# Three memory attentions reordered, router products placed inside the output projection, expert sums moved behind the second chunk, and the first weight home freed in halves

**Trace summary.** The page is one execution under the profiler, slowest core; times in us unless marked ns, Lnnn a source line. Parts: engine busy times, 40 slices in busy tenths (PEclk is TensorE's granted clock), DMA queues, the critical chain, the costliest instruction groups (busy, mean ns, idle before and its releaser), DMA issues.

```text
span 2997.6 us, 44678 instructions
## 1 busy us (share of the span) xinstructions
PE 2888.3 (96%) x18678; PEld 2235.5 (75%) x18678; DVE 1331.7 (44%) x2547; ACT 604.2 (20%) x1256; POOL 9.9 (0%) x19
## 2 busy tenths in 40 slices
PE   8999999999999899999899999999999999999999
PEld 7988999868543343343344599987899999977999
DVE  5432896522212111211121476645566666653665
ACT  2220331221211111111111210134311110153210
POOL 0000000000000000000000000000000000000000
PEclk9999999999999999999999999999999999999999
DMA  6334544424899999999999744540444444531541
GB/s 234 141 113 145 193 169 169 144 109 169 353 432 432 433 430 432 432 431 432 431 431 431 335 169 169 206 166 29 163 169 168 176 169 169 211 113 62 192 169 71
DMA packets 37826, 718.85 MB, mean 240 GB/s; under 512 B 4172, under 2 KB 4300, under 8 KB 6304
## 3 DMA queue, kind: packets, MB, share of 16 engines
q1 hardware_dynamic: 35280, 705.73, 58.6%
q0 software_dynamic: 2384, 10.76, 1.0%
HBM read 715.34 MB, written 1.12 MB: 239 GB/s over the span
## 4 chain that ended last, share of the span: by engine, by line
PE 82%; DMA 12%; DVE 2%; ACT 2%; issue 1%; SPq 0%; POOL 0%; ACTq 0%; DVEq 0%
PE ps L603 64%; DMA sb_weights<-stream 12%; PE ps L1511 9%; PE ps L1531 4%; PE ps L1489 2%; PE ps L1449 2%; PE ps L934 1%; DVE sb_x L2505 1%; ACT sb_weights L1712 0%; PE ps L1477 0%; PE ps L885 0%; DVE sb_h L2256 0%; DVE sb_softmax_stats L2374 0%; ACT sb_squares L1793 0%; DVE sb_squares L2224 0%
## 5 line engine op out<-in xcount | busy, mean ns | idle before, releaser
L603 PE MATMUL ps<-sb_h,sb_weights 128*128 128x128 f32 (+1 forms) x3360 | 534.0, 314 | 16.3 <-DMA sb_weights<-stream 7.6
L603 PEld LDWEIGHTS ps<-sb_h,sb_weights 128*128 128x128 f32 x3360 | 478.8, 192 | 53.6 <-DVE sb_h L2256 11.6
L1511 PE MATMUL ps<-sb_weights,sb_k 128*64 128x512 f32 x1536 | 340.2, 595 | 16.7 <-DMA sb_weights<-stream 9.8
L2905 DVE TENSOR_TENSOR sb_v<-ps,sb_small 128x256 f32<-128x256 f32 x128 | 48.3, 419 | 676.0 <-PE ps L1477 676.0
L603 PE MATMUL ps<-sb_weights 128*128 128x256 f32 (+1 forms) x1744 | 302.0, 329 | 7.8 <-ACT sb_weights L1712 5.5
L603 PEld LDWEIGHTS ps<-sb_weights 128*128 128x128 f32 x1744 | 267.3, 191 | 34.6 <-issue 7.0
L1511 PEld LDWEIGHTS ps<-sb_weights,sb_k 128*64 128x64 f32 x1536 | 109.5, 137 | 216.7 <-issue 204.3
L603 PE MATMUL ps<-sb_v,sb_weights 128*128 128x128 f32 x2240 | 265.3, 275 | 0.0
L603 PEld LDWEIGHTS ps<-sb_v,sb_weights 128*128 128x128 f32 x2240 | 257.5, 192 | 0.0
L603 PE MATMUL ps<-sb_a,sb_weights 128*128 128x128 f32 (+1 forms) x1640 | 234.9, 300 | 1.1 <-DVE sb_a L2685 1.1
L603 PEld LDWEIGHTS ps<-sb_a,sb_weights 128*128 128x128 f32 x1640 | 216.5, 191 | 13.2 <-issue 3.5
(11 more groups left out here) (360 smaller groups left out, 3345.4 us busy)
## 6 DMA issues: line engine op xcount, KB each, us to landing
sb_weights<-stream SPq DMA_DIRECT2D x72, 4096.0 KB, 28.1
sb_weights<-stream SPq DMA_DIRECT2D x142, 2048.0 KB, 7.8
sb_a<-stream SPq DMA_DIRECT2D x24, 4096.0 KB, 27.7
sb_a<-mem POOLq DMA_DIRECT2D x3, 1024.0 KB, 13.9
sb_weights<-stream SPq DMA_DIRECT2D x2, 1024.0 KB, 7.3
sb_a<-tables POOLq DMA_DIRECT2D x1, 2048.0 KB, 14.2
sb_a<-tables POOLq DMA_DIRECT2D x1, 1536.0 KB, 12.5
sb_small<-small SPq DMA_DIRECT2D x1, 1305.5 KB, 13.6
```

Source lines behind the costliest of these rows:

```text
L603: ins = pe.matmul(out, lhsT, rhs, start=start, stop=stop, skip_group_check=skip)
L1511: ins = pe.matmul(ps[own[e], :], XG[:, k * PAIR + e * LOT:k * PAIR + (e + 1) * LOT], w[e](k * 512, 512), start=k == 0, stop=k == KT - 1)
L2905: ins = dve.tensor_tensor(by_lot(z, s), by_lot(PS[TURNED[c][0]][:, :], s), bias.unsqueeze(3).broadcast_to([P, 2, 2, LOT]), ALU.add)
```

**Timings so far.**

- time, median of three runs: 3003.11 us (2995.12 to 3004.02)
- span of the profiled execution: 2997.6 us
- TensorE (PE) busy: 2888.3 us, 96% of the span
- VectorE (DVE), ScalarE (ACT) busy: 1331.7 us (44%), 604.2 us (20%)
- read from HBM: 715.34 MB, 239 GB/s over the span
- memory traffic in the expert stage, slices of 75 us from 825 to 1650 us: 430 to 433 GB/s
- chain that ended last, by engine: PE 82%, DMA 12%, DVE 2%, ACT 2%, issue 1%

**Task.**

```python
def memory_cross_attention(h, m, w_q, w_kv, w_o):        # second block
    q = (h @ w_q).reshape(b, s, MEM_HEADS, MEM_HEAD_DIM)
    kv = m @ w_kv
    k = kv[..., :d].reshape(b, -1, MEM_HEADS, MEM_HEAD_DIM)
    v = kv[..., d:].reshape(b, -1, MEM_HEADS, MEM_HEAD_DIM)
    scores = jnp.einsum('bshd,bmhd->bhsm', q, k).astype(jnp.float32) / math.sqrt(MEM_HEAD_DIM)
    p = jax.nn.softmax(scores, axis=-1).astype(v.dtype)
    o = jnp.einsum('bhsm,bmhd->bshd', p, v).reshape(b, s, d)
    return o @ w_o

def moe_ffn(h, w_router, b_router, w1, b1, w2, b2):      # top 4 of 32 experts
    logits = (hf @ w_router + b_router).astype(jnp.float32)
    top_val, top_idx = lax.top_k(logits, TOP_K)
    gates = jax.nn.softmax(top_val, axis=-1)
...
    def expert_block(args):
        e, tok, g = args
        xb = hf[tok]
        gu = xb @ w1[e] + b1[e]
        gate = jnp.minimum(gu[:, :D_FF_2], SWIGLU_LIMIT)
        up = jnp.clip(gu[:, D_FF_2:], -SWIGLU_LIMIT, SWIGLU_LIMIT)
        act = (up + 1.0) * gate * jax.nn.sigmoid(SWIGLU_ALPHA * gate)
        return (act @ w2[e] + b2[e]) * g[:, None]
```

**Patch.** The order of TensorE's work in the memory attentions changes: two heads are turned one after the other, and the wait for a head's copied result is taken tile by tile inside the output projection. ScalarE gets its own order to match (`memory_softmax`). The router's products for a pair of tiles run inside the last part of the second block's output projection, as soon as the tiles are normalised, and the sum of squares for the factor follows them. The two tiles that were cleared by VectorE are cleared by GpSimd. The experts' sums (`spread`) move from behind the first chunk of a pair to behind the second, and the wait for the bias load goes with them. The first home is freed in halves at the start of the expert stage, and the last chunk of each two pairs is loaded in halves.

```diff
@@ -806,7 +806,7 @@
             def late_sums(name):
-                b = ring_bank((name, 0))
+                b = banks.begin(pe, (name, 0), 0) if name == "n_moe" else ring_bank((name, 0))
                 pe.wait_ge(sem("squares_summed"), LATE[name] + 1)
                 if name == "n_mix":
                     pe.wait_ge(sem("const_loaded"), 16)
@@ -1152,23 +1152,23 @@
                                      tr(h)[:, s * T:(s + 1) * T], s == 0, s == 1)
                     ins.then_inc(banks.filled[b], 1)
-                def onward(ks):
-                    for k in ks:
-                        banks.wait_emptied(pe, (name, "out", k * P // dh))
-                    if ks[0] == 0:
-                        for i in range(4):
-                            banks.begin(pe, (f"{name}_o", i), 4 + i)
+                def onward(ks, between=lambda i: None):
                     if ks[0] % 4 == 0:
                         weights[0] = next_chunk()
                     w, last = weights[0], ks[-1] == n_tiles - 1
                     order = [(k, 2 * i + m) for i in range(4) for k in ks for m in range(2)] if last else [
                         (k, m) for k in ks for m in range(KT)]
                     for k, m in order:
+                        if m == 0:
+                            banks.wait_emptied(pe, (name, "out", k * P // dh))
+                        if k == 0 and m % 2 == 0:
+                            banks.begin(pe, (f"{name}_o", m // 2), 4 + m // 2)
                         ins = mm(PS[4 + m // 2][:, (m % 2) * T:(m % 2 + 1) * T],
                                  w[:, (k % 4) * D + m * P:(k % 4) * D + (m + 1) * P], O_tiles[k],
                                  k == 0 and m % 2 == 0, k == n_tiles - 1, True)
                         if k == n_tiles - 1 and m % 2:
                             ins.then_inc(banks.filled[4 + m // 2], 1)
+                            between(m // 2)
                     if ks[-1] % 4 == 3:
                         end_chunk()
@@ -1182,32 +1182,33 @@
                     logits(1)
                     query(3)
                     turned(0)
+                    turned(1)
                     logits(2)
                     logits(3)
                     result(0)
-                    turned(1)
+                    result(1)
                     onward([0, 1])
-                    result(1)
                     turned(2)
-                    result(2)
                     turned(3)
                     onward([2, 3])
+                    result(2)
                     result(3)
-                    onward([4, 5, 6, 7])
+                    router_bias()
+                    onward([4, 5, 6, 7], router_part)
                 else:
                     logits(1)
                     head_sums(f"{l}_nmq")
                     logits(2)
                     layer_memory_half(l, 7)
+                    turned(0)
                     logits(3, bank=5)
-                    turned(0)
                     turned(1)
                     result(0)
+                    result(1)
                     onward([0])
                     turned(2)
-                    result(1)
+                    turned(3)
                     onward([1])
-                    turned(3)
                     result(2)
                     result(3)
                     onward([2, 3])
@@ -1392,50 +1393,68 @@
             down("w_out2", tiles(O[:, 4 * T:], 4) + tiles(O, 4),
                  ready=lambda k: k % 2 == 0 and norm_part(pe, "n_pool" if k < 4 else "n_sb", k % 4 // 2),
                  between={1: lambda: sums("n_sb")})
+            def router_bias():
+                b = banks.begin(pe, "router_bias", 0)
+                for half_ in range(2):
+                    ins = mm(PS[b][:, half_ * 16:half_ * 16 + 16], ones[0:1, :],
+                             S("b_router", half_ * 16, half_ * 16 + 16)[0:1, :], True, True)
+                ins.then_inc(banks.filled[b], 1)
+            def router_products(part):
+                b = banks.of["router"][0]
+                norm_part(pe, "n_moe", part)
+                for k in (2 * part, 2 * part + 1):
+                    for t in range(2):
+                        ins = mm(PS[b][:, t * E:(t + 1) * E], h[k][:, t * P:(t + 1) * P], S("w_router", k * E, (k + 1) * E),
+                                 k == t == 0, k == KT - 1, True)
+                return ins
+            def router_part(i):
+                if i == 0:
+                    begin_norm("n_moe")
+                    banks.begin(pe, "router", 1)
+                else:
+                    router_products(i - 1)
+                if i == 3:
+                    turned_tokens(0, 0)
+                    turned_tokens(1, 0)
+            def router_ends():
+                router_products(3).then_inc(banks.filled[banks.of["router"][0]], 1)
+            H_TOK_BANK = {(0, 0): 2, (1, 0): 3, (0, 1): 4, (1, 1): 5}
+            def turned_tokens(t, u):
+                b = banks.begin(pe, ("h_tok", t, u), H_TOK_BANK[t, u])
+                for q in range(4):
+                    ins = pe.transpose(PS[b][:, q * P:(q + 1) * P], h[4 * u + q][:, t * P:(t + 1) * P], ident)
+                ins.then_inc(banks.filled[b], 1)
             memory("b2", "n_memq2", 2)
-            begin_norm("n_moe")
-            b = ring_bank("router_bias")
-            for half_ in range(2):
-                ins = mm(PS[b][:, half_ * 16:half_ * 16 + 16], ones[0:1, :], S("b_router", half_ * 16, half_ * 16 + 16)[0:1, :],
-                         True, True)
-            ins.then_inc(banks.filled[b], 1)
-            norm_done(pe, "n_moe")
-            b = ring_bank("router")
-            for t in range(2):
-                for k in range(KT):
-                    ins = mm(PS[b][:, t * E:(t + 1) * E], h[k][:, t * P:(t + 1) * P], S("w_router", k * E, (k + 1) * E),
-                             k == 0, k == KT - 1)
-                if t == 0:
-                    late_sums("n_moe")
-            ins.then_inc(banks.filled[b], 1)
-            def turned_tokens(t):
-                for u in range(2):
-                    b = ring_bank(("h_tok", t, u))
-                    for q in range(4):
-                        ins = pe.transpose(PS[b][:, q * P:(q + 1) * P], h[4 * u + q][:, t * P:(t + 1) * P], ident)
-                    ins.then_inc(banks.filled[b], 1)
-            turned_tokens(0)
+            router_ends()
+            late_sums("n_moe")
+            turned_tokens(0, 1)
+            turned_tokens(1, 1)
             pe.wait_ge(sem("chosen"), 2)
-            b = ring_bank("places")
+            b = banks.begin(pe, "places", 1)
             mm(PS[b][:, 0:E], C("upto"), CHOSEN[:, 0:E], True, True)
             for col, first in ((E, C("upto")), (2 * E, ones)):
                 mm(PS[b][:, col:col + E], ones, CHOSEN[:, 0:E], True, False)
                 ins = mm(PS[b][:, col:col + E], first, CHOSEN[:, E:2 * E], False, True)
             ins.then_inc(banks.filled[b], 1)
-            turned_tokens(1)
+            pe.wait_ge(sem("gates_ready"), 2)
+            b = banks.begin(pe, "gates_turned", 0)
+            for t in range(2):
+                ins = pe.transpose(PS[b][0:E, t * P:(t + 1) * P], GATE_TOK[:, t * E:(t + 1) * E], ident)
+            ins.then_inc(banks.filled[b], 1)
             for i in range(4):
                 b = banks.begin(pe, ("moe", i), 4 + i)
                 mm(PS[b][:, 0:1], ones, ZERO[:, 0:1], True, False, True)
-            pe.wait_ge(sem("gates_ready"), 2)
-            b = ring_bank("gates_turned")
-            for t in range(2):
-                ins = pe.transpose(PS[b][0:E, t * P:(t + 1) * P], GATE_TOK[:, t * E:(t + 1) * E], ident)
-            ins.then_inc(banks.filled[b], 1)
-            banks.wait_emptied(pe, "gates_turned")
-            pe.wait_ge(sem("b_down_loaded"), 16)
             assert chunk[0] == MOE_FIRST and not pending[0]
             first_lots.base[:] = banks.fills[0:4]
@@ -1467,6 +1486,8 @@
                     used[0] += 1
                     home = n % MOE_HOMES
                     pe.wait_ge(L.loaded[home], (two * 3 + (n // MOE_HOMES + 1)) * (16 * L.transfers))
+                    if n == MOE_HOMES and L is first_lots:
+                        pe.wait_ge(sem("early_half_loaded"), 16)
                     return [lambda at, cols, e=e: HOMES[home][:, e * CH + at:e * CH + at + cols] for e in range(2)]
                 def turn(c):
@@ -1503,6 +1524,8 @@
                     freed[0] += 1
                     ins.then_inc(L.freed, 1)
+                half_more = sem("half_freed") if L is first_lots else sem("more_half_freed")
                 for c in range(4):
                     w = weights()
                     ps = begin(MULTIPLIED[c])
@@ -1510,11 +1533,16 @@
                         for e in range(2):
                             ins = pe.matmul(ps[own[e], :], XG[:, k * PAIR + e * LOT:k * PAIR + (e + 1) * LOT],
                                             w[e](k * 512, 512), start=k == 0, stop=k == KT - 1)
```

(124 more changed lines are left out.)

**Estimate beforehand.** TensorE was taken to bound the kernel ahead of and behind the experts, the weight stream the experts; 4.9, 2.1, 0.2 and 3.5 us sum to 10.7 us, giving 2992.4 us, range 2985.5 to 2999.0 us.

**Effect.** Faster: a run takes 0.54% less time than it did.

The changed kernel takes 2984.99 us in the median of four runs (2983.22 to 2985.95), beside 3001.63 us for the kernel before; the ratio is 0.9946, with a 95% interval of 0.9933 to 0.9958. In a longer series of 19 runs the kernel before had a median of 2999.99 us (2995.26 to 3003.02). The profiled spans differ by 13.4 us.

A forecast was written before the change was run, and what follows sets the result against it.

The forecast's parts named there:

- the layers' attentions: Later layers' memory attentions, behind the experts: twelve waits for ScalarE's copies hold 8.3 us; two reordered attentions were to give 3.5 us.
- The way to the first expert product: Ahead of the experts: the first expert product, at 772.99 us before, was to come 4.9 us earlier.
- The waits in the second block's attention: Second block's memory attention: TensorE's four waits for ScalarE's copies of a head were to go, 3.9 us.
- rearranged router work: Router ahead of the experts: later gather wait and a table load go, normalising factor comes later; 1.0 us net gain.
- The stream: Expert stage's weight stream: was to gain 2.1 us, the seventh chunk freed after 25.7 us against 27.8 us.
- the requests for the sixth and seventh chunk: Expert stage: sixth chunk's transfer to go 14.2 us behind the first product instead of 18.05 us, the seventh at 25.7 us.
- the last chunk's halves: End of the expert stage: loading the last chunk in halves was to give 0.2 us, TensorE reaching it as it lands.
- the forecast's basis: Expert stage: bound by its weights at 430 to 433 GB/s, so when the stream begins to run without a gap counts.

**Why the prediction was wrong in its size.**

The main cause of the measured gain, 3001.63 to 2984.99 us, is in two places. Ahead of the experts, TensorE reached the first expert product 7.0 us sooner and freed the first home sooner after it, so that the next weights were asked for before the weight stream ran dry; a hole of about 7 us in the stream (transfers busy 0.29 of the time from 772 to 782 us before, 0.95 after) closed, and the experts ended 7.54 us sooner. In the third block, the two layers' memory attentions took 43.00 us each instead of 46.18 us: 6.4 us. The direction was forecast; the time fell 0.5 us below the range, which ended at 2985.5 us, and 7.4 us below the forecast of 2992.4 us. Of these, 3.1 us are not the change's: the forecast's 10.7 us were taken from 3003.11 us, the median of three runs of the kernel before, and 19 runs have a median of 2999.99 us.

**The step that failed: the layers' attentions, put at 3.5 us.** They gave 6.36 us. In the kernel before with these two attentions alone changed, each took 43.00 us as well and the time went from 2999.99 to 2993.70 us. The forecast took 3.5 us out of 8.3 us of waits in twelve stretches. Two things were missed. Eight of those stretches, 2 x 2.52 us, lay in the two attentions, and all but 2 x 0.33 us went: 4.38 us. And a wait costs more than the idle that the profile shows: six stretches fewer gave 1.98 us beyond their idle, 0.33 us each. With the layers' order put back, four stretches came back with 3.38 us of idle and cost 4.82 us, 0.36 us each beyond the idle; with the second block's order put back, three came back with 3.02 us and cost 3.74 us, 0.24 us each. The Trainium skill, "TensorE: Matmul & The Clock Gate", "Step-by-step: what each phase is for", says why: the drain of one matmul overlaps the fill of the next, which a matmul that stands alone can't use. The traces here agree in kind: in the changed kernel 16 products began at 711.27 us and are shown with 3.62 us, and the next row begins 0.16 us before their end, at 714.73 us; a row behind a wait has no such overlap, and 16 products behind one are shown with 3.72 us. That is 0.26 us; what the rest of the 0.33 us is stays open.

**The way to the first expert product, put at 4.9 us.** It became 7.0 us shorter. The waits in the second block's attention went as forecast but for 0.69 us; with that order put back in the changed kernel, the first product came 3.74 us later and the time was 2989.51 us. The other 3.3 us are not the 1.0 us of rearranged router work that the forecast had. They fit TensorE's granted clock: before, over the 20 us from 752 to 772 us it was 0.66 of the full 2.4 GHz, which is 13.6 us at 1.2 GHz (0.34 x 20 x 2), and after the change 0.83, which is 6.8 us; 6.8 us less at half clock are 3.4 us of work, an estimate that takes all work there to double. Eight tiles of tokens were turned in 1.95 us in the kernel before, inside that stretch, and in 1.07 us in the changed one, ahead of it, while the waits from the projection to the first expert product hardly changed: 2.03 and 1.79 us, beside 0.99 us just ahead of that product in both. The row of the kernel before:

```profile
757.07 1.95 PE L1417 MATMUL ps<-sb_const,sb_h 128*128 128x128 f32 x8
```

The place of the router's products inside the projection isn't the reason: with them behind the projection the stretch was as long (0.83), the first product came 0.4 us earlier, and the kernel took 2985.05 us. Which part of the rearranged router shortens that stretch, or whether it is where the stretch happened to fall, stays open: all six traces with the rearranged router have 6.8 to 10.4 us of it, and of the two with the instructions of the kernel before one has 13.6 us and the other 20.6 us (0.57 over the same 20 us and 0.83 over the 10 us behind them).

**The stream, put at 2.1 us beyond the first product.** From the first product to the end of the experts the changed kernel gained only 0.54 us (919.21 to 918.67 us). The forecast counted this gain by the requests for the sixth and seventh chunk, each of which came where it was forecast (14.2 and 25.3 us behind the first product). It overlooked that the earlier first product and the earlier freeing close the same hole: from the third and fourth chunk's request, before 753 us, on, the stream ran through, and a stream without a hole has nothing more to gain from either. That is argued from the transfer shares; no run took the two apart. Asking for the third and fourth chunk 3.55 us earlier, with the router's products behind the projection, opened a small hole again and brought 0.30 us at the experts' end. So two errors in the stage cancelled by luck, 7.2 us forecast with the last chunk's halves and 7.54 us measured. The halves, put at 0.2 us, weren't run alone; the wait of 0.24 us for the last chunk is gone.

That the stream, and not TensorE, ends the experts was the forecast's basis, and it held. With the homes and sums put back and the fifth chunk asked for 9.01 us later besides, TensorE didn't wait for that chunk at its first use, yet the products of the stage's second-last chunk began 8.26 us later and the kernel took 2996.95 instead of 2985.22 us. With the homes and sums put back alone the experts ended 3.19 us later than in the changed kernel, 1.58 us of which were there at the first product, but the kernel took 2985.22 us; in its trace the third block ran 3.33 us faster at a clock that stayed up there. So freeing the home early and moving the sums showed 1.6 to 3.2 us in the stage and none in the time, and how much of the 2984.99 us they carry stays open.

**The range.** It was built on the terms above and had no room for the clock, whose half stretches move a time by 3.3 us without any change in the instructions: 40 us in the third block took 0.91 of full clock in the changed kernel and 1.00 with the homes put back. It also had no room for its starting point, whose three runs lay between 2995.12 and 3004.02 us. Counted from 2999.99 us, or with the attentions at 6.36 us, the same range would have held the measured time.

**What to carry to other kernels.**

Where transfers at a steady rate end a stage, look for the hole at the stage's start: the request that comes too late there moves the end by much of its delay (6.4 to 8.3 us of 9.0 us here), even if the engine doesn't wait for that transfer itself, and once the hole was closed, earlier requests ahead of it bought next to nothing (0.3 us for 3.55 us). Count a short wait of TensorE as its idle plus a quarter to a third of a microsecond, and turn two heads ahead of the first result so that ScalarE's copies have work to hide behind. Before two kernels are compared within a few tenths of a per cent, compare the granted clock stretch by stretch.

**What the hardware showed that was not expected.**

The granted clock fell to half in the router, a stretch of small products with waits, for 6.8 us (changed), 13.6 us (before) and 20.6 us (before with only the layers' attentions changed, the same instructions there). It fell again in the third block, behind 32 products of 8 columns, for about 7.2 us of 40 us in the changed kernel and not at all with the homes put back, where the same instructions came 2.5 us later. The Trainium skill, "TensorE: Matmul & The Clock Gate", "What's actually happening", has the chip judge activity on a timer that runs freely and doesn't start with the kernel, so that the moment of a change varies. The two stretches here agree with that: the same instructions at another moment got another clock.

From 1000 us to near the end of the experts the stream moved 428 to 433 GB/s in every kernel. The Trainium skill, "DMA: Bandwidth & Descriptors", "Where 436 GB/s comes from", puts the ceiling of the ports into on-chip memory at 435 GB/s; the rate here agrees. The same section has HBM bind such transfers at about 358 GB/s; the measured rate is above that, and the measurement decides.
